# Moving the first two feed-forward pairs' weight preparation, products and table loads in a one-core decoder layer

## The chip, the cores and the metric

The kernel is one program on one core of one Trainium2 chip. The metric is the device time of one execution in microseconds (us), the median of several runs. TensorE (PE) multiplies, VectorE (DVE), ScalarE (ACT) and GpSimd (POOL) do elementwise work, and SyncE (SP) issues the weight transfers from HBM. Each engine works through its own queue in order, and semaphores tie the queues together.

## The reference

One decoder layer for 512 prompt tokens and 64 sample tokens, 576 in all. Behind the three attention-like branches it computes:

```python
mix = (g[:, :, 0] * (o_sw @ lw['w_up_sw']) + g[:, :, 1] * (o_h @ lw['w_up_hg']) + g[:, :, 2] * (o_m @ lw['w_up_mx']))
h = layer_norm(ALPHA * x + mix @ lw['w_o'], lw['ln1_w'], lw['ln1_b'])
ff_gate, ff_up = jnp.split(h @ lw['w_ffn_in'], 2, axis=-1)
y = layer_norm(ALPHA * h + (jax.nn.silu(ff_gate) * ff_up) @ lw['w_ffn_out'], lw['ln2_w'], lw['ln2_b'])
```

D_MODEL is 1024, the hidden width 2816, all numbers are float32.

## The kernel before

**Tiles.** Activations lie transposed: channels on the 128 partitions in eight tiles, 576 tokens on the free axis in two halves of 288. A float32 product is made of three reduced-precision ones: each operand is split into a high part (`x_hi`, `w_hi`, made by an ACT copy) and a low part (`x_lo`, `w_lo`, the rest, made by a DVE subtraction), and PE adds hi*lo, lo*hi and hi*hi. An output tile of 128 channels by one token half takes 8 x 3 = 24 matmuls (L835 to L837).

**Order.** `schedule()` writes one list of steps (`SCHEDULE`); every engine walks it and does its own part of each step. The instructions of one engine therefore run in the order of that list, and a step placed early in the list blocks what is placed behind it until its operands are there.

**The stages around the change.** (1) The output projection `o`: 16 output tiles, halves in the order (0,0), (0,1), (1,0) ... (7,0), (7,1), (6,1) ... (1,1), with 14 loads of 512 KB, one for each new tile. Raw weights go through four buffers (`w_raw`); SP may issue the load of unit u when unit u-4 is used up (L1242, L1243). DVE finishes each output tile as `pre_norm` (L1892, L1895), POOL adds up the tiles of a half for the mean (L1412). (2) LayerNorm 1, one token half after the other: PE takes the mean (L1212, L1214), DVE subtracts it (`center`, L2288), ACT squares (L1784), PE sums, ACT computes Ln and Exp (L1789, L1792), DVE scales (`norm`, L2297), ACT writes `x_hi` (L1799), DVE `x_lo` (L1995). (3) The first two hidden tiles by ordinary products, in the order fg(0,0), fu(0,0), fg(1,0), fg(0,1), fu(0,1), fg(1,1), fu(1,0), fu(1,1), where fg is the gate part, fu the up part, and the brackets hold the hidden tile and the token half. These outputs rotate through PSUM banks 0, 1 and 2, so each must be read out before the third one after it can start. The gate is made of an ACT Tanh (L1502) and a DVE multiplication (L1851), which frees the bank; the hidden tile by DVE L1874. (4) The other 20 hidden tiles as "pairs" of gate and up weights: a Strassen-like scheme that replaces 8 block products by 7, named P1 to P7 (12 matmuls each, L926 to L929). P1, P2 and P3 take activations as they are; P5, P6, P7 and P4 take sums of them (`x_sum`, made in four steps `x_sums`, L1905 to L1919, with low parts by L1927). For each pair the weights are loaded (`up_weights`, `gate_weights`, L1250, L1253), combined on DVE (`combine` S1, S3, S2, S4, L1949), copied to high parts on ACT (`pair_hi`, L1472) and given low parts on DVE (`pair_lo`, L1965). ACT snapshots partial products (`snap`), DVE adds them (`sum`, L1974, L1981, L1988), ACT applies Silu (L1672), DVE multiplies (L2212, L2217).

**Where the pairs stand.** For pair q the products stand at `7 * q` plus the numbers of `PRODUCT_AT`, everything else at `7 * q` plus those of `BESIDE_AT`; the preparation of pair 0 stands between the steps of stage 3. ACT's function tables hold one set of functions at a time; a change of set is an ACT_TABLE_LOAD, which the compiler puts in front of the instruction that needs it.

```python
PRODUCT_AT = {"P5": 0, "P1": 2, "P2": 4, "P3": 5, "P6": 6, "P7": 8, "P4": 10}
```

Of the kernel before, what the change touches and what calls it, by code (L numbers as in the profile page):

```python
# [131 lines left out]
]  # L132
EARLY_HI = range(FIRST_PAIR, FIRST_PAIR + 6)
# [93 lines left out]
def schedule():  # L227
# [206 lines left out]
def build_decoder_layer(nc, a, outs_):  # L434
    ctx = ExitStack()
    with ctx:
# [340 lines left out]
        SILU = ("hq", "hg", "fg")  # L777
# [456 lines left out]
        def _(sp):  # L1234

            sp.dma_start(IDENT[:], a["c_ident"]).then_inc(ident_in, 16)
            for i in range(2):
                sp.dma_start(MX[i][:], a["mem_prompt"][P * i:P * i + P, :]).then_inc(memx_in[i], 16)
            for u in range(UNIT2):
                if u >= NRAW:  # L1240
                    unit_used(sp, u - NRAW)
                for dst, src in unit_source(u):  # L1242
                    sp.dma_start(dst, src).then_inc(raw_in[u % NRAW], 16)  # L1243
# [1143 lines left out]
```

## Time and profile before

| | us |
|---|---|
| median of 3 runs | 1121.41 (1120.8 to 1123.62) |
| the profiled execution, its own time | 1119.84 |
| its span in the trace | 1118.0 |
| PE busy | 1049.8 (94%) |
| DVE busy | 732.3 (65%) |
| ACT busy | 452.3 (40%) |
| POOL busy | 200.7 (18%) |

The profile comes from one execution. The span runs from its first to its last instruction; its own time is 1.84 us longer. All places in the trace are given in us from the start of the span.

### The profile page before, as it was taken

How to read it: one execution, taken by the hardware profiler on the slowest of the kernel's cores; microseconds unless marked ns; L12 is line 12 of the kernel's file. 1: busy time of each engine (PE TensorE's matmuls, PEld its weight loads, DVE VectorE, ACT ScalarE, POOL GpSimd, SP SyncE). 2: the span in 40 equal slices, each digit the busy share in tenths (PEclk: the TensorE clock that was granted, in tenths of full speed). 3: DMA queues.
4: the chain of work that ended last, by engine and by line, in shares of the span. 5: the costliest groups of instructions: out<-in, count | busy, mean ns of one | idle time of the engine just before them, and what ended most of it. 6: DMA issues, size and time to landing. Idle time of an engine off the chain costs nothing.

```text
span 1118.0 us, 19606 instructions
## 1 busy us (share of the span) xinstructions
PE 1049.8 (94%) x7854; PEld 1010.6 (90%) x7854; DVE 732.3 (65%) x1112; ACT 452.3 (40%) x860; POOL 200.7 (18%) x261
## 2 busy tenths in 40 slices
PE   5799999998999998899999998979999999999994
PEld 5799888987999997888999997879999999999994
DVE  3932377335678989973656579798888787723346
ACT  3633355442245454322522235555545454511221
POOL 3502000011146564463000024000000000000004
PEclk9999899999999999999999999999999999999997
DMA  8436111124321121143223246012323232422432
GB/s 257 119 115 225 39 57 58 57 94 146 121 76 53 43 61 54 57 117 101 77 76 94 86 143 189 1 57 78 112 79 111 81 109 65 134 72 85 133 102 91
DMA packets 167512, 106.87 MB, mean 96 GB/s; under 512 B 12072, under 2 KB 161248, under 8 KB 167408
## 3 DMA queue, kind: packets, MB, share of 16 engines
q1 hardware_dynamic: 161584, 85.01, 26.4%
q0 software_dynamic: 5184, 18.26, 5.1%
q10 hardware_dynamic: 656, 2.36, 0.6%
q8 instruction: 63, 1.03, 0.4%
q14 instruction: 25, 0.20, 0.1%
HBM read 99.65 MB, written 6.95 MB: 95 GB/s over the span
## 4 chain that ended last, share of the span: by engine, by line
PE 74%; DVE 15%; issue 3%; ACT 3%; DMA 1%; POOL 1%; SPq 1%; DVEq 0%; ACTq 0%; POOLq 0%
PE bank L835 12%; PE bank L836 11%; PE bank L837 11%; PE bank L926 6%; PE bank L928 6%; PE bank L929 6%; PE bank L883 3%; PE bank L881 3%; PE bank L882 3%; PE bank L1088 2%; DMA w_raw<-in_w_mem_kv 1%; PE bank L1071 1%; DVE decay_q L2085 1%; DVE a_masked L2098 1%; PE bank L1114 1%
## 5 line engine op out<-in xcount | busy, mean ns | idle before, releaser
L835 PE MATMUL bank<-x_lo,w_hi 128*128 128x288 f32 x864 | 267.4, 310 | 4.5 <-DVE x_lo L1995 2.3
L836 PE MATMUL bank<-x_hi,w_lo 128*128 128x288 f32 x864 | 256.5, 297 | 0.0
L837 PE MATMUL bank<-x_hi,w_hi 128*128 128x288 f32 x864 | 256.3, 297 | 0.0
L835 PEld LDWEIGHTS bank<-x_lo,w_hi 128*128 128x128 f32 x864 | 164.5, 190 | 13.1 <-issue 8.4
L836 PEld LDWEIGHTS bank<-x_hi,w_lo 128*128 128x128 f32 x864 | 164.5, 190 | 0.2
L837 PEld LDWEIGHTS bank<-x_hi,w_hi 128*128 128x128 f32 x864 | 164.0, 190 | 0.0
L750 DVE TENSOR_TENSOR w_lo<-w_raw,w_hi 128x1024 fp32r<-128x1024 f32 x66 | 86.0, 1306 | 66.4 <-ACT w_hi L1472 66.1
L1472 ACT ACTIVATE w_hi<-w_raw 128x1024 fp32r<-128x1024 f32 x88 | 92.5, 1054 | 63.5 <-PE bank L837 35.8
L926 PE MATMUL bank<-x_sum_lo,pair_hi 128*128 128x288 f32 x320 | 94.8, 296 | 5.5 <-DVE hidden L1874 1.8
L929 PE MATMUL bank<-x_sum_hi,pair_hi 128*128 128x288 f32 x320 | 94.4, 295 | 0.0
L750 DVE TENSOR_TENSOR w_lo_out<-w_raw_out,w_hi_out 128x1024 fp32r<-128x1024 f32 (+1 forms) x30 | 35.3, 1178 | 70.3 <-ACT w_hi_out L1472 70.1
L883 PE MATMUL bank<-hidden_hi,w_hi_out 128*128 128x288 f32 x264 | 77.9, 295 | 0.0
L881 PE MATMUL bank<-hidden_lo,w_hi_out 128*128 128x288 f32 x264 | 77.9, 295 | 0.0
L882 PE MATMUL bank<-hidden_hi,w_lo_out 128*128 128x288 f32 x264 | 77.9, 295 | 0.0
L926 PE MATMUL bank<-x_lo,pair_hi 128*128 128x288 f32 x240 | 70.6, 294 | 2.3 <-DVE weight_sums_lo L1965 2.3
L929 PE MATMUL bank<-x_hi,pair_hi 128*128 128x288 f32 x240 | 70.7, 294 | 0.0
L750 POOL TENSOR_TENSOR w_lo<-w_raw,w_hi 128x1024 fp32r<-128x1024 f32 x22 | 55.9, 2539 | 81.2 <-ACT w_hi L1472 81.2
L1472 ACT ACTIVATE w_hi_out<-w_raw_out 128x1024 fp32r<-128x1024 f32 (+1 forms) x30 | 29.6, 987 | 92.9 <-PE bank L883 81.0
L926 PEld LDWEIGHTS bank<-x_sum_lo,pair_hi 128*128 128x128 f32 x320 | 60.1, 188 | 6.5 <-issue 5.0
L929 PEld LDWEIGHTS bank<-x_sum_hi,pair_hi 128*128 128x128 f32 x320 | 60.3, 188 | 0.0
L835 PE MATMUL bank<-branch_lo,w_hi 128*128 128x288 f32 x192 | 60.0, 313 | 0.0
L1354 POOL TENSOR_TENSOR decay<-hb 128x128 f32<-128x128 f32 (+1 forms) x124 | 51.7, 451 | 39.4 <-DVE decay_q L2085 32.8
(319 smaller groups left out, 2621.4 us busy)
## 6 DMA issues: line engine op xcount, KB each, us to landing
w_raw<-in_w_in SPq DMA_DIRECT2D x46, 512.0 KB, 3.8
up_weights<-in_w_ffn_in SPq DMA_DIRECT2D x20, 512.0 KB, 3.8
gate_weights<-in_w_ffn_in SPq DMA_DIRECT2D x20, 512.0 KB, 5.0
w_raw_out<-in_w_ffn_out SPq DMA_DIRECT2D x20, 512.0 KB, 3.5
w_raw<-in_w_o SPq DMA_DIRECT2D x14, 512.0 KB, 3.4
w_raw<-in_w_mem_kv SPq DMA_DIRECT2D x8, 512.0 KB, 6.2
mem_ring<-in_mem_k_s POOLq DMA_DIRECT2D x8, 512.0 KB, 5.7
mem_ring<-in_mem_v_s POOLq DMA_DIRECT2D x8, 512.0 KB, 4.1
```

The costliest lines, as they stand in the source:

```text
L750: eng.tensor_tensor(lo_of_unit(u)[:, 0:n, :], raw_of(u)[:, 0:n, :], f32(hi_of_unit(u)[:, 0:n, :]), ALU.subtract).then_inc(w_lo_pool if u i ...
L835: pe.matmul(bank[:, 0:n], wh, lo, start=(i == 0), stop=False)
L836: pe.matmul(bank[:, 0:n], wl, hi, start=False, stop=False)
L837: mm = pe.matmul(bank[:, 0:n], wh, hi, start=False, stop=(i == len(parts) - 1))
L881: pe.matmul(bank[:, 0:TH], wh, lo, start=(i == 0), stop=False)
L882: pe.matmul(bank[:, 0:TH], wl, hi, start=False, stop=False)
L883: mm = pe.matmul(bank[:, 0:TH], wh, hi, start=False, stop=(i == len(parts) - 1))
L926: pe.matmul(bank[:, 0:TH], wh, xl[:, k, :], start=(first and k == 0), stop=False, skip_group_check=True)
L928: pe.matmul(bank[:, 0:TH], wl, xh[:, k, :], start=False, stop=False, skip_group_check=True)
L929: mm = pe.matmul(bank[:, 0:TH], wh, xh[:, k, :], start=False, stop=(k == KH - 1), skip_group_check=True)
L1354: pool.tensor_tensor(level_view(e[:, i, 0:w], m), v, v[:, :, m - 1:m].to_broadcast([P, w // (2 * m), 2 * m]), ALU.subtract)
L1472: return act.activation(dst, src, ACT.Copy)
```

## The change

- SP: the two loads of pair 0 are issued in front of the fifth `w_o` load, those of pair 1 in front of the tenth (`FIRST_PAIRS_AT`); before, all pair loads stood behind the last load of stage 3.
- The preparation of pair 0 (`combine`, `pair_hi`, `pair_lo`) moves beside outputs (3,0) to (7,0) of the `o` stage, except `pair_lo` A1, which stands behind `center` of the second half; the combines of pair 1 follow there, and `pair_hi` A0 of pair 1 beside (4,1).
- A one-element Ln (`ln_table`) is put at the start of the `o` stage and again behind (3,1).
- The gates of stage 3 become one ACT Silu that reads the bank and frees it (`gate_act`), at places of its own in the list: all four behind `norm` of the second half. `hidden_out` takes the place of DVE L1874.
- The low parts of the sums become steps of their own (`x_low`).
- The products of pairs 0 and 1 get a hand-written order (`FIRST_PRODUCTS`, `FIRST_BESIDE`): P1 and P2 of both pairs first.

```diff
+FIRST_PRODUCTS = [{"P1": 0, "P2": 1, "P5": 4, "P3": 5, "P6": 6, "P7": 8, "P4": 10},
+                  {"P1": 2, "P2": 3, "P5": 7, "P3": 9, "P6": 11, "P7": 15, "P4": 17}]
...
+    beside_o = {
+        (3, 0): [("combine", "S1", 0)],
+        (4, 0): [("combine", "S3", 0), ("combine", "S2", 0), ("pair_hi", "S1", 0), ("pair_hi", "A0", 0)],
+        (5, 0): [("combine", "S4", 0), ("pair_lo", "S1", 0)],
+        (6, 0): [("pair_hi", "S24", 0), ("pair_lo", "A0", 0), ("pair_hi", "A1", 0)],
+        (KT - 1, 0): [("pair_lo", "S24", 0)],
+        (4, 1): [("pair_hi", "A0", 1)],
+    }
+    steps.append(("ln_table",))
     for c, half in halves_order(O_TAIL):
         out(("o", c, half), extras=extras.get((c, half), ()))
         summed()
         pending.append(mean(1, O_TAIL, half, c))
+        steps += beside_o.get((c, half), [])
         if (c, half) == (KT - 1, 1):
             steps += [("center", 1, 0), ("fold", 1)]
+        if (c, half) == (KT - 5, 1):
+            steps.append(("ln_table",))
 
     first = ffn_order(0)
     out(first[0])
     summed()
-    steps.append(("center", 1, 1))
+    steps += [("center", 1, 1), ("pair_lo", "A1", 0), ("combine", "S1", 1), ("combine", "S3", 1), ("combine", "S2", 1),
+              ("combine", "S4", 1)]
     late = [out(first[1], late="all")]
-    steps += [("var", 1, 1), ("norm", 1, 1)]
+    steps += [("var", 1, 1), ("norm", 1, 1), ("gate_act", 0, 0), ("x_sums", 0), ("hidden_out", 0, 0)]
     late.append(out(first[2], late="all"))
-    steps += [("x_sums", 0), ("combine", "S1", 0), ("combine", "S3", 0)]
+    steps += [("gate_act", 1, 0), ("x_sums", 1)]
     out(first[3])
...
+            o_unit = OUTS["o", 0, 0][0][0]
+            FIRST_PAIRS_AT = (o_unit + 4, o_unit + 9)
...
+                if u in FIRST_PAIRS_AT:
+                    sp.wait_ge(mix_split, 2 * KT)
+                    load_pair(FIRST_PAIRS_AT.index(u))
...
+            def gate_act(idx, half):
+                key = "fg", idx, half
+                b = main_bank(key)
+                act.wait_ge(out_ready, OUT_NO[key] + 1)
+                if idx == 0:
+                    act.wait_ge(ln_lo[half], KT)
+                act.activation(SG[2 * idx + half][:], BANK[b][:, 0:TH], ACT.Silu).then_inc(bank_free[b], 1)
...
+                elif what == "ln_table":
+                    act.activation(LBT[:, 8:9], EPS[:, 0:1], ACT.Ln)
```

SP's queue in the `o` stage. `w_raw_51` to `_54` are the four raw buffers, `up_weights_168` and `gate_weights_166` the weights of pair 0. Before:

```order
L1243 DMA w_raw_53<-in_w_o 128x8x128 [waits out_ready]
L1243 DMA w_raw_54<-in_w_o 128x8x128 [waits out_ready]
L1243 DMA w_raw_51<-in_w_o 128x8x128 [waits out_ready]
L1243 DMA w_raw_52<-in_w_o 128x8x128 [waits out_ready]
L1243 DMA w_raw_53<-in_w_o 128x8x128 [waits out_ready]
L1243 DMA w_raw_54<-in_w_o 128x8x128 [waits out_ready]
```

And now:

```order
L1285 DMA w_raw_53<-in_w_o 128x8x128 [waits out_ready]
L1285 DMA w_raw_54<-in_w_o 128x8x128 [waits out_ready]
L1285 DMA w_raw_51<-in_w_o 128x8x128 [waits out_ready]
L1285 DMA w_raw_52<-in_w_o 128x8x128 [waits out_ready]
L1270 DMA up_weights_168<-in_w_ffn_in 128x8x128 [waits mix_split,out_ready]
L1273 DMA gate_weights_166<-in_w_ffn_in 128x8x128
L1285 DMA w_raw_53<-in_w_o 128x8x128
```

The fifth `w_o` load now stands behind two other transfers of the same size.

DVE's queue beside outputs (4,0) and (5,0) of the `o` stage. Before:

```order
L750 TENSOR_TENSOR w_lo_55<-w_raw_51,w_hi_60 128x1024 [waits w_hi]
L1892 SCALAR_TENSOR_TENSOR pre_norm<-x_lo,bank 128x288 [waits out_ready]
L1895 SCALAR_TENSOR_TENSOR pre_norm<-x_hi,pre_norm 128x288 [waits bank_free2]
L750 TENSOR_TENSOR w_lo_56<-w_raw_52,w_hi_61 128x1024 [waits w_hi]
L1892 SCALAR_TENSOR_TENSOR pre_norm<-x_lo,bank 128x288 [waits out_ready]
L1895 SCALAR_TENSOR_TENSOR pre_norm<-x_hi,pre_norm 128x288 [waits bank_free0]
```

And now:

```order
L775 TENSOR_TENSOR w_lo_55<-w_raw_51,w_hi_60 128x1024 [waits w_hi]
L1928 SCALAR_TENSOR_TENSOR pre_norm<-x_lo,bank 128x288 [waits out_ready]
L1931 SCALAR_TENSOR_TENSOR pre_norm<-x_hi,pre_norm 128x288 [waits bank_free2]
L1994 TENSOR_TENSOR up_weights_168<-gate_weights_166,up_weights_168 128x512 [waits combined,gate_in0]
L1994 TENSOR_TENSOR weight_sums_171<-weight_sums_171,gate_weights_166 128x512
L775 TENSOR_TENSOR w_lo_56<-w_raw_52,w_hi_61 128x1024 [waits w_hi]
L1928 SCALAR_TENSOR_TENSOR pre_norm<-x_lo,bank 128x288 [waits out_ready]
L1931 SCALAR_TENSOR_TENSOR pre_norm<-x_hi,pre_norm 128x288 [waits bank_free0]
L1994 TENSOR_TENSOR weight_sums_171<-gate_weights_166,weight_sums_171 128x512 [waits combined]
L2010 TENSOR_TENSOR weight_sums_lo_178<-weight_sums_171,pair_hi_164 128x512 [waits combined,pair_hi]
```

Combines and a low part of pair 0 stand between the output tiles.

ACT's queue from the gate fg(0,0) to the gate fg(1,0); `gate_77` is that of fg(0,0), `gate_78` first holds the reciprocal deviation of the second token half. Before:

```order
L1502 ACTIVATE gate_77<-bank 128x288 [waits ln_lo0,out_ready]
L1784 ACTIVATE squares<-pre_norm 128x288 [waits centered,var_ready]
L1784 ACTIVATE squares<-pre_norm 128x288 [waits centered] x6
L1784 ACTIVATE squares<-pre_norm 128x288 [waits bank_free6]
L1789 ACT_TABLE_LOAD
L1789 ACTIVATE gate_78<-bank,eps 128x288 [waits var_ready]
L1792 ACT_TABLE_LOAD
L1792 ACTIVATE gate_78<-gate_78 128x288 [waits bank_free5]
L1799 ACTIVATE x_hi<-pre_norm,vectors 128x288 [waits ln_scaled] x8
L1502 ACTIVATE gate_79<-bank 128x288 [waits out_ready]
```

And now:

```order
L1826 ACTIVATE squares<-pre_norm 128x288 [waits centered,var_ready]
L1826 ACTIVATE squares<-pre_norm 128x288 [waits centered] x6
L1826 ACTIVATE squares<-pre_norm 128x288 [waits bank_free6]
L1831 ACTIVATE gate_78<-bank,eps 128x288 [waits var_ready]
L1834 ACT_TABLE_LOAD
L1834 ACTIVATE gate_78<-gate_78 128x288 [waits bank_free5]
L1841 ACTIVATE x_hi<-pre_norm,vectors 128x288 [waits ln_scaled] x8
L1541 ACT_TABLE_LOAD [waits ln_lo0]
L1541 ACTIVATE gate_77<-bank 128x288 [waits out_ready]
L1504 ACTIVATE x_sum_hi<-x_sum 128x1152 [waits x_sum]
L1541 ACTIVATE gate_79<-bank 128x288 [waits out_ready]
```

The read-out of fg(0,0) moved from ahead of the squares to behind the eight `x_hi` and a table load.

## Rows read from the trace of the kernel before

**Rows 1.** The page: busy time, share of the span, and instructions.

```profile
PE 1049.8 (94%) x7854; PEld 1010.6 (90%) x7854; DVE 732.3 (65%) x1112; ACT 452.3 (40%) x860; POOL 200.7 (18%) x261
```

**Rows 2.** Windows: PE, PEld, DVE, ACT, POOL busy, PEclk, DMA share, GB/s.

```profile
650.00:660.00 10.00, 10.00 (x77) 10.00 (x77) 7.66 (x10) 3.18 (x3) 2.41 (x3) 1.00 0.56 167
...
680.00:690.00 10.00, 9.23 (x63) 8.20 (x62) 9.88 (x20) 6.02 (x11) 1.29 (x2) 1.00 0.73 210
...
730.00:735.00 5.00, 2.73 (x21) 2.52 (x20) 5.00 (x5) 3.26 (x5) 0.00 (x0) 1.00 0.26 75
```

**Rows 3.** PE timeline: start, us, engine, line, operation, [idle before <-releaser].

```profile
725.52 0.29 PE L837 MATMUL bank<-x_hi,w_hi 128*128 128x288 f32 x1
...
727.58 0.37 PE L926 MATMUL bank<-x_sum_lo,pair_hi 128*128 128x288 f32 x1 [1.77 <-DVE hidden L1874]
...
734.85 0.37 PE L926 MATMUL bank<-x_lo,pair_hi 128*128 128x288 f32 x1 [2.27 <-DVE weight_sums_lo L1965]
...
742.75 0.37 PE L926 MATMUL bank<-x_sum_lo,pair_hi 128*128 128x288 f32 x1 [1.05 <-issue]
...
752.36 0.30 PE L926 MATMUL bank<-x_sum_lo,pair_hi 128*128 128x288 f32 x1
```

**Rows 4.** DMA issues, windows 640.8:641.5, 684.5:685.5, 686.1:687; last column us to landing.

```profile
w_raw<-in_w_o SPq DMA_DIRECT2D x1, 512.0 KB, 3.4
...
w_raw<-in_w_ffn_in SPq DMA_DIRECT2D x1, 512.0 KB, 3.8
...
gate_weights<-in_w_ffn_in SPq DMA_DIRECT2D x1, 512.0 KB, 6.8
```

**Rows 5.** Timeline of DVE in the `o` stage and the first LayerNorm half.

```profile
642.28 1.59 DVE L750 TENSOR_TENSOR w_lo<-w_raw,w_hi 128x1024 fp32r<-128x1024 f32 x1 [0.37 <-ACT w_hi L1472]
...
664.31 3.01 DVE L2288 TENSOR_TENSOR pre_norm<-pre_norm,bank 128x288 f32<-128x288 f32 x8
...
675.87 1.83 DVE L750 TENSOR_TENSOR w_lo<-w_raw,w_hi 128x1024 fp32r<-128x1024 f32 x1
...
682.70 1.36 DVE L2297 SCALAR_TENSOR_TENSOR pre_norm<-pre_norm,vectors,gate 128x288 f32<-128x288 f32 x3
```

**Rows 6.** Timeline of DVE: combines and low parts of pairs.

```profile
735.75 0.69 DVE L1949 TENSOR_TENSOR weight_sums<-up_weights 128x512 f32<-128x512 f32 x1
...
739.65 1.22 DVE L1965 TENSOR_TENSOR gate_weights_lo<-gate_weights,pair_hi 128x1024 fp32r<-128x1024 f32 x1
...
747.86 0.45 DVE L2217 TENSOR_TENSOR hidden<-gate,bank 128x288 f32<-128x288 f32 x1
...
749.93 0.69 DVE L1965 TENSOR_TENSOR weight_sums_lo<-weight_sums,pair_hi 128x512 fp32r<-128x512 f32 x1
```

**Rows 7.** Timeline of ACT.

```profile
676.36 1.28 ACT L1789 ACT_TABLE_LOAD   x1
...
702.26 0.50 ACT L1789 ACTIVATE gate<-bank,eps 128x288 f32<-128x288 f32 x1 [2.74 <-PE bank L1226]
...
702.78 1.28 ACT L1792 ACT_TABLE_LOAD   x1
...
710.70 0.39 ACT L1502 ACTIVATE gate<-bank 128x288 f32<-128x288 f32 x1
...
742.26 0.39 ACT L1472 ACTIVATE gate<-bank 128x288 f32<-128x288 f32 x1
```

**Rows 8.** PE timeline: the second half's mean, and the ends of fg(1,0) and fg(0,1).

```profile
692.43 1.30 PE L1212 MATMUL bank<-exp,ones 128*128 128x288 f32 x2 [2.07 <-POOL exp L1412]
...
705.09 0.30 PE L837 MATMUL bank<-x_hi,w_hi 128*128 128x288 f32 x1
...
712.55 0.37 PE L836 MATMUL bank<-x_hi,w_lo 128*128 128x288 f32 x1
```

**Rows 9.** Windows with the lower clock, columns as in rows 2.

```profile
692.50:695.50 3.00, 3.00 (x9) 2.43 (x10) 2.37 (x6) 0.22 (x1) 0.00 (x0) 0.50 1.17 290
...
709.50:712.50 3.00, 2.99 (x12) 2.53 (x11) 3.00 (x8) 1.27 (x3) 0.00 (x0) 0.50 0.00 0
```

More of the change, by code:

```diff
@@ L132 @@
 ]
+FIRST_PRODUCTS = [{"P1": 0, "P2": 1, "P5": 4, "P3": 5, "P6": 6, "P7": 8, "P4": 10},
+                  {"P1": 2, "P2": 3, "P5": 7, "P3": 9, "P6": 11, "P7": 15, "P4": 17}]
+FIRST_BESIDE = [
+    {("snap", "s1"): 1.05, ("sum", "C11"): 2.1, ("pair_silu", 0): 2.5, ("snap", "s5"): 5.05},
+    {("snap", "s1"): 3.05, ("sum", "C11"): 4.1, ("pair_silu", 0): 11.4, ("snap", "s5"): 8.05,
+     ("snap", "s2"): 12.02, ("sum", "C12"): 12.4, ("pair_silu", 1): 12.75},
+]
 EARLY_HI = range(FIRST_PAIR, FIRST_PAIR + 6)
@@ L140, in pair_steps @@
     for q in range(PAIRS):
-        steps += [(7 * q + at, ("product", name, q)) for name, at in PRODUCT_AT.items()]
-        steps += [(7 * q + at, (what, which, q)) for at, what, which in BESIDE_AT
-                  if q or what not in ("pair_hi", "combine", "pair_lo")]
+        first = q < len(FIRST_PRODUCTS)
+        products = FIRST_PRODUCTS[q].items() if first else [(name, 7 * q + at) for name, at in PRODUCT_AT.items()]
+        steps += [(at, ("product", name, q)) for name, at in products]
+        for at, what, which in BESIDE_AT:
+            if first and what in ("pair_hi", "combine", "pair_lo"):
+                continue
+            moved = FIRST_BESIDE[q] if first else {}
+            steps.append((moved.get((what, which), 7 * q + at), (what, which, q)))
         if FIRST_PAIR + q in EARLY_HI:
@@ L1234, in _, with load_pair @@
         def _(sp):
[L1236 to L1243, printed above, removed]
             w_ffn = a["w_ffn_in"].rearrange("(k p) n -> p k n", p=P)
-            sp.wait_ge(mix_split, 2 * KT)
-            for q in range(PAIRS):
+            o_unit = OUTS["o", 0, 0][0][0]
+            FIRST_PAIRS_AT = (o_unit + 4, o_unit + 9)
+            def load_pair(q):
                 c0 = (FIRST_PAIR + q) * P
@@ L1253, in _ @@
                 sp.dma_start(A0[q % 2][:], w_ffn[:, :, c0:c0 + P]).then_inc(gate_in[q % 2], 16)
+            sp.dma_start(IDENT[:], a["c_ident"]).then_inc(ident_in, 16)
+            for i in range(2):
+                sp.dma_start(MX[i][:], a["mem_prompt"][P * i:P * i + P, :]).then_inc(memx_in[i], 16)
+            for u in range(UNIT2):
+                if u >= NRAW:
+                    unit_used(sp, u - NRAW)
+                if u in FIRST_PAIRS_AT:
+                    sp.wait_ge(mix_split, 2 * KT)
+                    load_pair(FIRST_PAIRS_AT.index(u))
+                for dst, src in unit_source(u):
+                    sp.dma_start(dst, src).then_inc(raw_in[u % NRAW], 16)
+            for q in range(2, PAIRS):
+                load_pair(q)
             for u in range(UNIT2, len(UNITS)):
@@ L1497, in main @@
                     act.wait_ge(out_ready, no + 1)
-                    if kind == "fg" and idx == 0:
-                        act.wait_ge(ln_lo[half], KT)
-                    if kind in ("fg", "gate0", "gate1", "gate2"):
+                    if kind in ("gate0", "gate1", "gate2"):
                         wait_gate_free(key)
@@ L1662, in _ @@
                     copy(TSH[:, i], TS[:, i]).then_inc(x_sum_hi, 1)
+                elif what == "ln_table":
+                    act.activation(LBT[:, 8:9], EPS[:, 0:1], ACT.Ln)
+                elif what == "gate_act":
+                    gate_act(*rest)
                 elif what == "pair_hi":
@@ L1869, in main @@
                         dve.tensor_tensor(mix, mix, gate, ALU.add).then_inc(gate_used, 1)
-                elif kind == "fu":
-                    dve.wait_ge(out_ready, OUT_NO[key] + 1)
-                    gate = SG[2 * (idx % 2) + half][:]
-                    out_saved(dve, ("fg", idx, half))
-                    dve.scalar_tensor_tensor(out=HID[idx][:, cols], in0=gate, scalar=0.5, in1=bank, op0=ALU.mult,
-                                             op1=ALU.mult).then_inc(bank_free[b], 1)
                 elif kind == "y":
@@ L2199, in _ @@
                     x_sums(rest[0])
+                elif what == "x_low":
+                    x_low(rest[0])
+                elif what == "hidden_out":
+                    hidden_out(*rest)
                 elif what == "combine":
```

30 lines of the change are left out of this document (17 added, 13 removed).

## The prediction

> **What bounds the kernel now.** The page comes first: PE is busy for 94% of the span, every other engine far less [rows 1], so only what makes PE wait, or run at the lower clock, costs time. The PE timeline shows where it waits near the change. Stage 3 ends with the matmul at 725.52; the products of pairs 0 and 1 then start after holes, four in all, the first at 727.58 and the last at 742.75 [rows 3]. From there PE runs without a hole, a product of 12 matmuls taking 1.59 us, and the thirteenth product, P5 of pair 2, starts at 752.36 [rows 3]. Twelve products are 19.1 us of the 26.7 between 725.65 and 752.36: the holes hold **7.6 us**. Their releasers are DVE instructions (a hidden tile, low parts of weights) and a snapshot that ACT makes late, at 742.26 [rows 3, 7]. This is what the change can take away.
>
> Next, the DVE windows ahead of it. In the `o` stage DVE works 7.66 of 10 us; from 680 to 690 it works 9.88 of 10 [rows 2], and its norm at 682.70 [rows 5] is the last step of that chain. What comes late on DVE before that stretch comes out late behind it. Last, ACT: its place in the list decides when banks come free.
>
> **1. Loads in the `o` stage.** The fifth `w_o` load feeds the `w_lo` at 642.28 [rows 5]; less ACT's copy (1.06) and the handovers it landed at 641.1, and less its 3.4 us [rows 4] it was issued at 637.65. It will now stand behind two transfers of its own size. In the burst from 685 on, the first load landed 3.8 us after its issue and the third 6.8 after its own, 1 us later: 7.8 from the first issue, or 2 us for each transfer added [rows 4]. At that rate this load takes 3.4 + 4.0 = 7.4; the ends are 6.6 and 7.8. The weights are there at 645.1 and `w_lo` starts near 646.2. DVE stands idle until then. PE needs the tile at 647.2 and loses under 1 us, which is inside the delay that follows.
>
> **2. Preparation of pair 0 beside it.** From 646.2 DVE has, up to `center`: six `w_lo` at 1.15 start to start (an operation of that size takes 1.22 alone [rows 6]), seven output tiles at 0.95, four combines (2.8) and three low parts (0.6 + 1.15 + 1.15) [rows 6]: 19.2 us. Five POOL sums run beside it. The `w_lo` at 642.28 took 1.59 and one in the saturated stretch 1.83, against 1.22 alone [rows 5, 6], so a POOL sum costs DVE 0.36 to 0.6: 1.8 to 3.0, I take 2.4. `center` starts at 646.2 + 19.2 + 2.4 = 667.8 instead of 664.31 [rows 5], **3.5 late**. Bounds: 2.0 (landing at 644.3, 0.36 a sum) and 4.5. The mean on PE waits for tile (7,0) on DVE, 1 to 2 us later than before; that lies inside the same delay. From there the list has the same DVE work as before until the second `center`, so the delay goes through whole. The rest of the preparation (a low part and four combines, 4 us) lies in DVE's wait between the second `center`, over before 698, and the second norm, which starts when the Exp behind the load at 702.78 is done, near 704.5 [rows 7]: free.
>
> **3. Ln table ahead.** The load at 676.36 goes [rows 7], but DVE reaches norm only at 682.70 [rows 5], 2.8 us after its operand, so nothing is won; the second `ln_table` puts a load and a tiny activation (1.5) ahead of the next `w_hi`, against 1.28 saved: +0.2. The Ln load of the second half was hidden already: behind it ACT waits 2.74 us for PE, until 702.26 [rows 7]. The Exp load at 702.78 stays on the chain. Terms 1 to 3: **+3.7**.
>
> The rule that speaks here is in the Trainium skill, ScalarE: Activation LUTs, section Table sets: the hidden batching unit: Ln followed by Exp needs one table load, since one set holds both. The trace disagrees: there is a load between the Ln at 702.26 and the Exp [rows 7]. By the rule the second half's Exp load would go as well; I carry it as a rival.
>
> **4. Gates behind norm.** The fourth tile of stage 3, fg(0,1), goes into the bank of fg(0,0). ACT freed it long before; now it does so behind the eight `x_hi`. Before, the instruction behind the last of these started at 710.70 [rows 7]. Now a Silu table load stands there (1.28 like the others), then the gate (0.4): the bank is free at 712.4, and fg(0,1) starts at 712.45. Before, PE went on to it from 705.09, paced by `x_lo`, and ended it at 712.68 [rows 8]. At full clock 24 matmuls take 3.2: end 715.65, 3.0 later. And PE has then been idle for 7.2 us. Twice in this stage, after a wait of 2.07 us [rows 8] behind matmuls paced by `x_lo`, and after such paced matmuls alone, the granted clock was 0.50, which is 1.2 GHz, for 3.4 us with the edges [rows 9]; a matmul then starts each 0.24 us instead of 0.133. I expect the same at the restart: 14 matmuls at 0.107 more, 1.5. Ends: nothing, and all 24 slow (2.6). Sum **+4.5** (3.0 to 5.6). The low stretch of before inside this tile needs no correction, as 712.68 contains it.
>
> The Trainium skill, TensorE: Matmul & The Clock Gate, section HAM oscillation, says that waits between groups of matmuls make each group restart cold. By it the term is 4.5, without it 3.0.
>
> **5. Holes of the pairs.** Everything that made the four holes is now done earlier: at the end of stage 3 DVE holds only sums and low parts that are due later than their products, P1 and P2 need no sums, and the four of them cover 6.4 us. The 7.6 go. One new hole comes: P3 of pair 0 directly behind P5 in the same bank, with ACT's snapshot between. A snapshot started at 742.26 released PE at 742.75 [rows 3, 7]; with the last matmul's run-out and the semaphore that is 0.7. **-6.9** (-5.5 to -7.6).
>
> **6. DVE behind it.** P4 of pair 0 now stands eleventh instead of ninth, P5 of pair 2 thirteenth as before. Behind P4 DVE does the hidden half (0.45), combine S4 and the low part of S1, on which P5 of pair 2 waits; before, this was ready at 750.6 for 752.36 [rows 3, 6]. Now it starts two products later: 0.2 + 0.5 + 0.6 + 0.7 = 2.0 against the 1.6 of the one product between: 0.4 late. Then a `sum` C12, three low parts (3.4), `hidden_lo` (0.7) and C22 stand ahead of P4 of pair 1, some 5.5 us for 4.8: about 1.1 more. **+1.5** (0 to 2.5).
>
> Nothing behind pair 2 changes. **Sum:** 3.7 + 4.5 - 6.9 + 1.5 = **+2.8**: 1122.6 on the profiled execution's 1119.84, which stands 1.6 below the median; on the median, **1124.2**.
>
> **The rivals.** *Absorbed:* the `o` stage takes the preparation with a delay of 2 us at most, and term 6 is nil: 2.2 + 4.5 - 6.9 = -0.2, 1121. For it: DVE has 2.3 us in 10 free there [rows 2]. Against: it must first stand idle for the late load. *Faster:* moreover the burst lands quickly and leaves 1 us, and PE restarts at full clock: 1 + 3.0 - 7.6 = -3.6, 1117.8. For it: the holes of rows 3 brought no fall, the granted clock there is 1.00 [rows 2]. Against: the idle time here is more than three times as long. *Slower:* the clock falls once more, at the mean or at fg(0,0), which the delay lengthens (1.5), all of fg(0,1) runs slow (+1.1), the delay is 4.5 (+0.8), term 6 is 2.5 (+1): +7.2, 1128.6. It decides from two of these together. *Not what it says:* the low parts of pair 1, now behind a `w_lo` whose `w_hi` waits behind the late gate of fg(0,1), are late again for P1 of pair 1, and half the holes return: +3 on mine, 1127. *One set for Ln and Exp:* the rule's result, 1.3 less than mine, 1122.9.
>
> **How the numbers follow.** Forecast 0.45, absorbed 0.15, faster 0.12, slower 0.17, not what it says 0.08, one set 0.03. Runs of this kernel tell about 0.3% (3.4 us) from no change: below 1118.0 is faster, above 1124.8 slower. Faster: 0.10. Slower: the two slower cases and a third of the forecast's own spread of +/-2, 0.39. Same: 0.51. The range leaves out the faster case and half the slower one: 1119.3 to 1128.6.
>
> **What would show it.** The fifth `w_o` `w_hi` near 645 and `center` of the first half near 668; PE idle for some 7 us before the fourth tile of stage 3, released by ACT's gate, and a PEclk of 0.50 behind it; no hole between the eight tiles and the first five products; P5 of pair 2 starting near 755 (752.36 before). The forecast is wrong if fg(0,1) starts at the first `x_lo`, if DVE still has idle time ahead of the first `center`, or if holes with a low part as releaser remain among the products.

## The result and the profile after

| | before | after |
|---|---|---|
| median, us | 1120.25 (1114.53 to 1123.72, 20 runs) | 1122.65 (1120.76 to 1127.28, 20 runs) |
| the profiled execution, us | 1119.84 | 1122.74 |
| its span, us | 1118.0 | 1120.9 |

The ratio of after to before is 1.0028, with a 95% interval of 1.0017 to 1.0039: the changed kernel is 3.1 us slower (1.9 to 4.4). The forecast was +2.8.

The first line of the page of after hardly differs from [rows 1]: PE is busy for the same 1049.8 us, and what has moved is seen only in its timeline and its clock.

```profile
PE 1049.8 (94%) x7854; PEld 1013.4 (90%) x7854; DVE 727.8 (65%) x1108; ACT 453.8 (40%) x862; POOL 205.4 (18%) x261
```

The chain runs from the loads over ACT and DVE to PE. First ACT in the `o` stage, then around the second norm; the columns are start, duration, engine, line, operation, and in brackets the idle time before it with what ended it.

```profile
645.31 1.06 ACT L1504 ACTIVATE w_hi<-w_raw 128x1024 fp32r<-128x1024 f32 x1 [6.59 <-DMA w_raw<-in_w_o]
...
663.75 1.06 ACT L1504 ACTIVATE w_hi<-w_raw 128x1024 fp32r<-128x1024 f32 x1 [3.48 <-DMA w_raw<-in_w_o]
...
705.24 0.50 ACT L1831 ACTIVATE gate<-bank,eps 128x288 f32<-128x288 f32 x1 [3.56 <-PE bank L1251]
705.76 1.28 ACT L1834 ACT_TABLE_LOAD   x1
...
713.79 1.28 ACT L1541 ACT_TABLE_LOAD   x1
715.08 0.41 ACT L1541 ACTIVATE gate<-bank 128x288 f32<-128x288 f32 x1
```

Two `w_o` loads arrive late, not one: the fifth (645.31) behind the loads of pair 0, and the tenth (663.75) behind those of pair 1. Between Ln and Exp there is a table load, as before [rows 7]. The gate of fg(0,0) stands behind the eight `x_hi` and a table load of its own.

DVE, with the first `center` (L2337) and the second norm (L2346):

```profile
646.40 1.23 DVE L775 TENSOR_TENSOR w_lo<-w_raw,w_hi 128x1024 fp32r<-128x1024 f32 x1 [4.66 <-ACT w_hi L1504]
...
664.84 1.23 DVE L775 TENSOR_TENSOR w_lo<-w_raw,w_hi 128x1024 fp32r<-128x1024 f32 x1 [2.27 <-ACT w_hi L1504]
...
668.83 1.54 DVE L2337 TENSOR_TENSOR pre_norm<-pre_norm,bank 128x288 f32<-128x288 f32 x4
...
707.53 1.38 DVE L2346 SCALAR_TENSOR_TENSOR pre_norm<-pre_norm,vectors,gate 128x288 f32<-128x288 f32 x3 [2.47 <-ACT gate L1834]
```

The row at 646.40 was at 642.28 before, and `center` at 668.83 was at 664.31 [rows 5]: 4.1 and 4.5 later. In the window of the `o` stage whose twin stands in [rows 2] DVE now works 9.91 of 10 us instead of 7.66:

```profile
650.00:660.00 10.00, 10.00 (x78) 10.00 (x77) 9.91 (x13) 5.33 (x6) 3.84 (x4) 1.00 0.59 166
```

PE, with all its waits over 0.2 us between the second mean and P2 of pair 2, and the start of the variance's matmuls (701.16):

```profile
696.94 0.72 PE L1237 MATMUL bank<-exp,ones 128*128 128x288 f32 x2 [2.08 <-POOL exp L1446]
...
701.16 1.13 PE L1251 MATMUL bank<-squares,ones 128*128 128x288 f32 x4
...
715.54 0.61 PE L860 MATMUL bank<-x_lo,w_hi 128*128 128x288 f32 x1 [7.19 <-ACT gate L1541]
...
742.14 0.40 PE L951 MATMUL bank<-x_lo,pair_hi 128*128 128x288 f32 x1 [0.50 <-ACT exp L1504]
...
754.04 0.37 PE L951 MATMUL bank<-x_sum_lo,pair_hi 128*128 128x288 f32 x1 [0.44 <-DVE weight_sums_lo L2010]
...
759.94 0.40 PE L951 MATMUL bank<-x_sum_lo,pair_hi 128*128 128x288 f32 x1 [0.90 <-DVE hidden L2033]
```

The four holes of [rows 3] (idle time of PE ahead of a product) are gone. In their place stand the wait of fg(0,1) (7.19) and three short ones: P3 of pair 0, the sixth product, behind its snapshot (0.50), P5 of pair 2 (0.44) and P4 of pair 1 (0.90). The clock, in the columns of [rows 2]: the stretch that was at 0.50 behind the mean before [rows 9] is at 1.00, and there is a low one behind the long wait.

```profile
692.50:695.50 3.00, 2.17 (x12) 1.71 (x12) 2.96 (x7) 2.51 (x4) 0.41 (x1) 1.00 0.78 207
713.00:720.00 7.00, 4.46 (x18) 4.46 (x19) 4.91 (x11) 4.86 (x6) 0.00 (x0) 0.51 0.00 0
720.00:722.00 2.00, 2.00 (x16) 2.00 (x16) 0.00 (x0) 0.99 (x2) 0.00 (x0) 1.00 0.00 0
```

### The profile page after: what moved, and what is told of

The parts are those of the page before. It is cut to its first block, busy times and chain, and to the rows that moved or that the text cites. A ratio compares the mean times of both kernels' runs of the same rounds, so it can differ in the third digit from the quotient of the medians.

```text
span 1120.9 us, 19606 instructions
## 1 busy us (share of the span) xinstructions
PE 1049.8 (94%) x7854; PEld 1013.4 (90%) x7854; DVE 727.8 (65%) x1108; ACT 453.8 (40%) x862; POOL 205.4 (18%) x261
## 4 chain that ended last, share of the span: by engine, by line
PE 75%; DVE 12%; ACT 4%; issue 3%; DMA 3%; POOL 1%; SPq 1%; DVEq 0%; ACTq 0%; POOLq 0%
PE bank L860 12%; PE bank L861 12%; PE bank L862 11%; PE bank L951 7%; PE bank L954 6%; PE bank L953 6%; PE bank L908 3%; PE bank L906 3%; PE bank L907 3%; PE bank L1113 2%; DMA w_raw<-in_w_mem_kv 1%; DMA w_raw<-in_w_o 1%; DVE decay_q L2130 1%; PE bank L1096 1%; ACT w_hi L1504 1%
```

## The experiments

All kernels are compared with the kernel before on the same chip. Because the traces differ by some 5 us before the `o` stage begins, places are compared by the **stretch** from the first matmul on `mix` to P2 of pair 2, which is 127.5 us before (631.19 to 758.73) and 130.6 after (631.03 to 761.64). A ratio of 1.0028 less one of 0.9988, for instance, is 0.0040 of 1120, or 4.5 us; the intervals of two such ratios together leave some 2 us each way on such a difference. Two traces of the changed kernel give stretches of 130.6 and 130.0, so less than some 0.6 us isn't read from one trace against another.

**The loads alone.** The kernel before, with the pair loads where the change has them.

```diff
+            FIRST_PAIRS_AT = (o_unit + 4, o_unit + 9)
...
+                if u in FIRST_PAIRS_AT:
+                    sp.wait_ge(mix_split, 2 * KT)
+                    load_pair(FIRST_PAIRS_AT.index(u))
...
```

> The kernel before, with SP's loads alone moved as in the change (pair 0 ahead of the fifth w_o load, pair 1 ahead of the tenth); preparation, gates, table loads and products are those of before. Theory (transfers): the tenth w_o load lands near 663.6, its w_lo starts at 664.8, so the first center starts near 668, 3.5 to 4 us late, with no added work on DVE; the time is 2 to 3 us above the kernel before. Rival (DVE work): DVE catches up, center starts before 665.5 and the time is that of before within 0.5 us.

Measured: 1123.42 us, ratio 1.0031 (1.0014 to 1.0049), stretch 130.9. Timelines of ACT and DVE:

```profile
649.22 1.06 ACT L1481 ACTIVATE w_hi<-w_raw 128x1024 fp32r<-128x1024 f32 x1 [7.38 <-DMA w_raw<-in_w_o]
...
666.70 1.06 ACT L1481 ACTIVATE w_hi<-w_raw 128x1024 fp32r<-128x1024 f32 x1 [6.84 <-DMA w_raw<-in_w_o]
...
670.73 1.55 DVE L2297 TENSOR_TENSOR pre_norm<-pre_norm,bank 128x288 f32<-128x288 f32 x4
```

This `o` stage began at 634.15, so `center` comes 36.6 us after its start instead of 33.1: 3.5 late without any preparation work beside it. The delay reaches the end whole (3.4 in the stretch, 3.5 in the time, where 2 to 3 were expected). Twice ACT waits some 7 us for a `w_o` load.

**The loads ahead of SP's wait.** The changed kernel, with the pair loads issued before SP waits for the raw buffer, not behind that wait. Those of pair 1 also stand two `w_o` loads further on, ahead of the wait for the twelfth and no longer in front of the tenth.

```diff
-            FIRST_PAIRS_AT = (o_unit + 4, o_unit + 9)
+            FIRST_PAIRS_AT = (o_unit + 4, o_unit + 11)
...
-                if u >= NRAW:
-                    unit_used(sp, u - NRAW)
                 if u in FIRST_PAIRS_AT:
                     sp.wait_ge(mix_split, 2 * KT)
                     load_pair(FIRST_PAIRS_AT.index(u))
+                if u >= NRAW:
+                    unit_used(sp, u - NRAW)
```

> The changed kernel, but the two loads of pair 0 are issued as soon as the mix is done, ahead of SP's wait for the fifth w_o buffer, and those of pair 1 ahead of the wait for the twelfth, so that no w_o load stands behind them. Theory (the late w_o loads make the delay of the first center, 668.83 against 664.31): the w_hi with a DMA as releaser near 645 and 663.8 go back to 641.2 and 658, the first center starts at 664.7 to 665.5, and the kernel is 2.5 to 3.5 us faster than the changed one. Rival (DVE's added work makes it): center still starts after 667 and the gain is under 1 us.

Measured: 1119.28 us, ratio 0.9991 (0.9975 to 1.0007), stretch 126.5: 4.1 us less than the changed kernel, where 2.5 to 3.5 were expected. Its `o` stage began at 632.55. One window of it, then rows of ACT, SP and DVE:

```profile
650.00:660.00 10.00, 10.00 (x78) 10.00 (x77) 9.93 (x13) 6.48 (x8) 3.32 (x3) 1.00 0.56 168
```

```profile
644.35 1.06 ACT L1504 ACTIVATE w_hi<-w_raw 128x1024 fp32r<-128x1024 f32 x1 [4.11 <-DMA w_raw<-in_w_o]
```

```profile
658.73 0.58 SPq L1270 DMA_DIRECT2D up_weights<-in_w_ffn_in  x1
```

```profile
666.15 2.27 DVE L2337 TENSOR_TENSOR pre_norm<-pre_norm,bank 128x288 f32<-128x288 f32 x6
```

`center` comes 33.6 us after the start: the loads and the whole preparation of pair 0 together delay it by 0.5 us. The late `w_o` loads make the delay: alone they cost 3.5 us of the 4.5, and without most of their lateness only 0.5 is left. The expectation had the fifth load back at its old place, and it isn't there: ACT copies it 11.8 us after the start of the stage, against 14.3 in the changed kernel (645.31) and 10.0 before:

```profile
641.19 1.06 ACT L1472 ACTIVATE w_hi<-w_raw 128x1024 fp32r<-128x1024 f32 x1 [2.31 <-DMA w_raw<-in_w_o]
```

The loads of pair 1 go out later here than in the changed kernel, 26.2 us after the start (658.73) and not 23.4 (654.44). So what cured the tenth `w_o` load may be that pair 1 moved two loads back, and not its place ahead of the wait; no run separates the two.

**The gate out of its bank.** The changed kernel, but ACT copies fg(0,0) to SBUF at the old place, and applies Silu to the copy at the new one.

```diff
+                elif key == ("fg", 0, 0):
+                    act.wait_ge(out_ready, no + 1)
+                    act.wait_ge(ln_lo[0], KT)
+                    copy(SG[0][:], bank).then_inc(bank_free[b], 1)
...
+                if (idx, half) == (0, 0):
+                    out_saved(act, key)
+                    act.activation(SG[0][:], SG[0][:], ACT.Silu).then_inc(silu_tanh, 1)
+                    return
...
```

> The changed kernel, but ACT copies the output fg(0,0) out of its bank at the old place in the list (ahead of the squares of the second half) and applies Silu to the copy at the new place; nothing else is different. Theory (the bank of fg(0,0) is what holds PE for 7.2 us): fg(0,1) starts at the first x_lo near 708 and is paced to about 715.7 instead of 720.7, no wait of PE with the gate as releaser is left, and the kernel is 4.5 to 5 us faster than the changed one, some 2 us below the one before. Rival (DVE's queue is late anyway, so the bank only hides it): PE waits later for w_lo or x_sum_lo instead, and the gain is under 1.5 us.

Measured: 1118.19 us, ratio 0.9988 (0.9972 to 1.0004), stretch 125.5: 4.5 us less than the changed kernel. PE timeline:

```profile
707.45 0.38 PE L860 MATMUL bank<-x_lo,w_hi 128*128 128x288 f32 x1 [1.12 <-DVE x_lo L2050]
...
714.22 0.40 PE L860 MATMUL bank<-x_lo,w_hi 128*128 128x288 f32 x1 [1.05 <-DVE hidden L1949]
```

The wait of 7.19 is 1.12 again, and fg(0,1) is paced by `x_lo` as before. The next tile, fu(0,1), now waits 1.05 for the hidden tile that reads fu(0,0) out of its bank.

**The old order of the products.** The changed kernel with `PRODUCT_AT` for pairs 0 and 1 too.

```diff
-        products = FIRST_PRODUCTS[q].items() if first else [(name, 7 * q + at) for name, at in PRODUCT_AT.items()]
+        products = [(name, 7 * q + at) for name, at in PRODUCT_AT.items()]
...
-            moved = FIRST_BESIDE[q] if first else {}
+            moved = {}
```

> The changed kernel with the product order, snapshots and sums of pairs 0 and 1 as in the kernel before (P5 of pair 0 first); the early preparation stays. Theory (the holes went because the preparation is early, not because sum-free products come first): no hole of more than 0.3 us among the first twelve products, and the holes of 0.50, 0.44 and 0.90 us that the new order makes are gone: 1.5 to 2 us faster than the changed kernel. Rival (the sums are late, so sum-free products are needed as cover): PE waits for x_sum_lo or a hidden tile ahead of P5, P6 or P7 of pair 0, 2 us or more slower than the changed kernel.

Measured: 1119.78 us, ratio 1.0004 (0.999 to 1.0019), stretch 128.1: 2.7 us less than the changed kernel. The products of pairs 0 and 1 run without a hole (windows, PE busy in the third column):

```profile
733.00:753.00 20.00, 20.00 (x153) 20.00 (x152) 13.89 (x19) 7.79 (x14) 0.00 (x0) 1.00 0.27 78
```

So the four holes go without the new order, and beside the early preparation that order only made three small ones. That it was the preparation which removed them is the likely reading (two of their four releasers were low parts of weights [rows 3]), but no run has it alone: the gates made by one ACT Silu and the low parts of the sums as steps of their own stayed in here too.

**Work for PE during the wait.** The changed kernel with 45 matmuls without use ahead of fg(0,1).

```diff
+                if key == ("fg", 0, 1):
+                    pe.wait_ge(bank_free[3], uses[3])
+                    for i in range(45):
+                        pe.matmul(BANK[3][:, 0:TH], WH[OUTS[key][0][0] % NHI][:, 0, :], XH[:, 0, 0:TH], start=True,
+                                  stop=True, skip_group_check=True)
```

> The changed kernel, with 45 matmuls without use put ahead of fg(0,1), into the fourth bank, which lies free there: TensorE has work for about 6 of the 7.2 us that it waits for the gate. fg(0,1) still starts when ACT has freed its bank. If the low clock behind the wait comes from the engine's idleness, the granted clock there is now 1.00 and fg(0,1) and what follows takes 1.5 to 2.2 us less (ratio to the kernel before near 1.001); the start of fg(0,1) is not moved. Rival: the clock falls there for another cause (it had already fallen 2 us before the restart, behind x_lo-paced matmuls), the low stretch stays 4 to 6 us long, and the time is that of the changed kernel, 1.0028.

Measured: 1121.21 us, ratio 1.0016 (1.0006 to 1.0027), stretch 128.2. Its PE timeline, then its windows:

```profile
716.24 0.40 PE L865 MATMUL bank<-x_lo,w_hi 128*128 128x288 f32 x1 [1.26 <-ACT gate L1546]
```

```profile
709.00:716.00 7.00, 5.98 (x46) 5.75 (x44) 7.00 (x17) 5.36 (x10) 0.00 (x0) 1.00 0.00 0
716.00:722.00 6.00, 5.76 (x43) 5.76 (x44) 3.48 (x7) 4.63 (x7) 0.00 (x0) 1.00 0.01 3
```

fg(0,1) starts 84.1 us after the first `mix` matmul (84.5 in the changed kernel), so the wait is as long. From there to P2 of pair 2 it takes 44.1 us instead of 46.1, and the clock is 1.00 throughout. The low clock behind the wait is caused by PE's idleness and costs 2.0 us in the trace; the medians give 1.3, with an interval on either ratio of about 1.2 us each way.

**Without the table loads ahead.** The changed kernel without its two `ln_table` steps.

```diff
-    steps.append(("ln_table",))
...
-        if (c, half) == (KT - 5, 1):
-            steps.append(("ln_table",))
```

> The changed kernel without its two steps that load the logarithm table ahead. By the prediction's third term this is worth nothing: the first Ln's load then lies in front of Ln, but DVE reaches the norm later than the exponential is there, and the second one is hidden in ACT's wait for TensorE; 0.2 us of the changed kernel, a ratio to the kernel before of 1.0026 to 1.0030. Rival: the loads ahead are worth one or both of 1.28 us, and the kernel without them is 1.3 to 2.5 us slower, 1.004 to 1.005.

Measured: 1122.53 us, ratio 1.0029 (1.0019 to 1.0040), that of the changed kernel (1.0028). ACT timeline of this run:

```profile
680.94 1.28 ACT L1828 ACT_TABLE_LOAD   x1
...
687.72 1.40 ACT L1838 ACTIVATE x_hi<-pre_norm,vectors 128x288 fp32r<-128x288 f32 x3 [2.27 <-DVE pre_norm L2343]
...
701.66 1.28 ACT L1828 ACT_TABLE_LOAD   x1
706.74 0.50 ACT L1828 ACTIVATE gate<-bank,eps 128x288 f32<-128x288 f32 x1 [3.80 <-PE bank L1248]
```

Both loads stand in front of their Ln again, and both are covered: behind the first ACT waits 2.27 us for DVE's norm, behind the second 3.80 us for PE. In this trace the clock fell behind the mean, from some place in the tile that follows it, and the stretch is 132.5; the median shows nothing of it. (The execution of this trace took 1124.52 us, 2.0 more than its kernel's median.)

**The changed kernel a second time.**

> The changed kernel, word for word, in a second execution that is profiled. In its first trace the low clock behind the mean, which the kernel before shows (692.5 to 695.6), is missing; the experiments show it in some kernels and not in others, with a wait of 2.06 to 2.08 us in all of them. If the change itself removes it (by the place of the wait among the other work), it is missing here too, and the second norm again comes 3.0 us late; if it comes and goes from execution to execution, this trace can show it, and the second norm then comes 4.5 us late, as the first center does. Either way the wait of 7.2 us and the low clock behind it are there.

Measured: 1122.6 us in one execution, stretch 130.0. Its PE timeline and windows:

```profile
696.87 0.72 PE L1237 MATMUL bank<-exp,ones 128*128 128x288 f32 x2 [2.07 <-POOL exp L1446]
```

```profile
692.50:695.50 3.00, 2.10 (x12) 1.63 (x12) 2.97 (x7) 2.43 (x3) 0.49 (x1) 1.00 0.75 201
713.00:720.00 7.00, 4.54 (x20) 4.55 (x21) 4.82 (x11) 4.85 (x6) 0.00 (x0) 0.52 0.00 0
```

The same picture, down to the second norm at 707.44: the low clock behind the mean is missing again. Of two traces of this kernel neither has it.

**The three edits together.** The copy of the gate, the earlier loads and the old order of the products.

> The changed kernel with three edits that have each been timed alone: fg(0,0) is copied out of its bank (gate_copy), the pairs' loads are issued ahead of the waits for the fifth and the twelfth output buffer (loads_early), and the products of pairs 0 and 1 stand in the old order (old_products). If the three act at different places, as I hold, the gains add: against the changed kernel (1.0028 of the one before) 4.5 + 4.1 + 2.7 = 11 us, a ratio near 0.993, 1112 to 1114 us; the stretch from the first mix matmul to the second product of pair 2, 127.5 us before and 130.6 after the change, should be near 120. Rival: they share one slack (what one gives the next finds already given, for example because DVE's chain through both norms sets the start of fg(0,1) whatever happens to the gate): then no more than the best of the three, a ratio of 0.997 to 0.999, stretch 125. The 1.05 us wait of fu(0,1) for the first hidden tile should be there in either.

Measured: 1113.72 us, ratio 0.9946 (0.9934 to 0.9959), stretch 122.1. Alone the three gave 4.5 + 4.1 + 2.7 = 11.3 us against the changed kernel, together they give 9.2, a difference that lies within the intervals of these ratios; in the stretches it is 11.7 and 8.5. Most of the single gains add, and the rival of a shared slack (0.997 to 0.999) is out. Its PE timeline and windows show most of what the stretch lacks:

```profile
690.64 1.30 PE L1237 MATMUL bank<-exp,ones 128*128 128x288 f32 x2 [2.06 <-POOL exp L1446]
...
696.29 4.04 PE L1251 MATMUL bank<-squares,ones 128*128 128x288 f32 x16
...
725.48 0.37 PE L951 MATMUL bank<-x_sum_lo,pair_hi 128*128 128x288 f32 x1 [1.08 <-DVE x_sum_lo L1982]
```

```profile
690.00:694.00 4.00, 3.36 (x11) 2.82 (x12) 2.98 (x6) 0.51 (x2) 0.50 (x1) 0.57 0.01 4
706.00:711.00 5.00, 4.62 (x19) 3.84 (x18) 5.00 (x12) 3.67 (x7) 0.00 (x0) 0.66 0.00 0
```

The low clock behind the mean is back. From the mean to the first matmul on `squares` PE takes 5.65 us (696.29 - 690.64) instead of 4.22 in the changed kernel (701.16 - 696.94), 1.4 more, behind the same wait of 2.06 to 2.08 us. And now that stage 3 ends early, the first sum of x is late for P5 of pair 0 by 1.1.

**The first gate by Tanh.** As `three`, but with fg(0,0) made by Tanh and two DVE operations at the old place, the first hidden tile ahead of the second norm, and the second `ln_table` left out.

```diff
-    steps += [("var", 1, 1), ("norm", 1, 1), ("gate_act", 0, 0), ("x_sums", 0), ("hidden_out", 0, 0)]
+    steps += [("hidden_out", 0, 0), ("var", 1, 1), ("norm", 1, 1), ("x_sums", 0)]
...
```

> As `three`, but fg(0,0) is not copied: its gate is worked by Tanh and two DVE operations at its old place, as in the kernel before, and the first hidden tile stands ahead of the second norm, so the second load of the Ln table ahead is left out. If fu(0,1) waits for the first hidden tile only because that tile stands behind the second norm, the 1.05 us wait is gone here and the kernel is 0.5 to 1 us faster than `three`; rival: the DVE work put ahead of the norm makes the norm and with it the x_lo of fg(0,1) later by its own 1 us, and the two are equal within 0.3 us.

Measured: 1113.58 us, ratio 0.9948 (0.9928 to 0.9968), stretch 122.6: equal to `three`. (One of its six runs took 3793.02 us, which nothing on record explains; the ratio leaves it out.) fu(0,1) starts without a wait, but it did nearly so in `three` (0.26), where the low clock inside fg(0,1) had covered it, and P5 of pair 0 now waits 1.99 us for its sum instead of 1.08. What one wait gave back the next took.

**One product changed.** As `three`, with P1 of pair 0 ahead of P5, and their snapshots with them.

```diff
-        products = [(name, 7 * q + at) for name, at in PRODUCT_AT.items()]
+        products = [(name, 7 * q + (at if q or name not in ("P1", "P5") else 2 - at)) for name, at in PRODUCT_AT.items()]
...
-            moved = FIRST_BESIDE[q] if first else {}
+            moved = {} if q else {("snap", "s1"): 1.05, ("snap", "s5"): 3.05}
```

> As `three`, but the first product of pair 0 that needs a sum of x (P5) changes places with the next (P1), which needs none; this is the idea of the change kept for a single product. If the new wait of 1.08 us in `three` is only for that sum, it goes and nothing takes its place: 1.1 us less than `three`, a ratio of 0.9936, the stretch from the first mix matmul to the second product of pair 2 at 121.0 us (122.1 in `three`). Rival: the low part behind it is as late and the wait moves on to the next product: no change to `three`, 0.9946.

Measured: 1112.14 us, ratio 0.9948 (0.9929 to 0.9968), stretch 122.3. The wait of 1.08 is gone, as the theory says, and still nothing is seen of it in the ratio or the stretch. Windows of this run:

```profile
690.00:694.00 4.00, 2.48 (x6) 1.94 (x7) 2.98 (x5) 0.19 (x1) 1.37 (x1) 0.61 0.02 4
694.00:698.00 4.00, 4.00 (x20) 4.00 (x19) 4.00 (x10) 2.93 (x8) 0.00 (x0) 0.54 0.00 0
706.00:711.00 5.00, 3.31 (x15) 2.17 (x15) 5.00 (x13) 3.38 (x8) 0.00 (x0) 1.00 0.00 0
```

Behind the mean the clock stays low for the whole tile here: 7.07 us from the mean to `squares` against 5.65 in `three`, 1.4 more than there; inside fg(0,1) it doesn't fall. Neither the theory nor its rival had that. The edit stands far behind this place in the program, and nothing in the trace links the two.

**Work for PE in the short waits.** As the last, with matmuls without use: 15 ahead of the mean, 8 ahead of fg(0,1), one ahead of each of its next six steps.

```diff
+            def filler(u, n):
+                pe.wait_ge(bank_free[3], uses[3])
+                for _ in range(n):
+                    pe.matmul(BANK[3][:, 0:TH], hi_of_unit(u)[:, 0, :], XH[:, 0, 0:TH], start=True, stop=True,
+                              skip_group_check=True)
...
+                    if key == ("fg", 0, 1) and i < 7:
+                        filler(u, 1 if i else 8)
...
+                        filler(u, 15)
...
```

> As `three_swap`, with matmuls without use into the fourth bank while TensorE waits: 15 ahead of the mean's wait for the sum, 8 ahead of the first x_lo of fg(0,1), and one ahead of each of the next six. In the trace of `three` the granted clock is 0.50 behind the mean (690.5 to 693.6) and in fg(0,1) (707.1 to 710.9). If too little work on TensorE is what lets it fall, both stretches are at 1.00 here and 2 to 2.8 us are saved: a ratio near 0.9915 and a stretch near 118.5 us. Rival: the clock falls all the same, or the matmuls without use delay the ones behind them by as much as they save: the time of three_swap, 0.993 to 0.995.

Measured: 1111.41 us, ratio 0.9941 (0.9919 to 0.9963), stretch 119.3, 3.0 less than the last. Windows:

```profile
690.00:694.00 4.00, 3.98 (x28) 3.59 (x26) 3.93 (x7) 1.80 (x3) 1.72 (x1) 1.00 0.20 50
694.00:698.00 4.00, 4.00 (x30) 3.79 (x29) 4.00 (x10) 2.94 (x8) 0.00 (x0) 1.00 0.01 4
706.00:711.00 5.00, 4.70 (x28) 3.52 (x27) 5.00 (x13) 3.69 (x6) 0.00 (x0) 1.00 0.00 0
```

In the trace the clock is 1.00 wherever it had fallen, and the mean-to-`squares` time is 4.24 us. In the medians only 0.7 us of the 3 are seen, less than the interval of either ratio (2.2 us each way): that the matmuls without use pay shows in the trace and stays open in the timed runs. The kernel is 6.6 us faster than the one before (4.1 to 9.1) and 9.7 faster than the changed one.

## Why the prediction was right, point by point

The sign, the size and the order of the terms held, one of them for another reason than the one given. Measured in the two traces:

| term | predicted | measured |
|---|---|---|
| 1 to 3: delay behind the second norm | +3.7 | +3.0 (4.5 at `center`, 1.5 of it given back by the clock) |
| 4: gates behind norm | +4.5 | +5.0 (from the last matmul of fg(1,0) to the end of fg(0,1) 12.8 us instead of 7.8, with 7.19 of waiting and 2.0 of low clock in it) |
| 5: holes of the pairs | -6.9 | -6.9 (7.6 gone, 0.7 for P3 behind P5) |
| 6: DVE behind it | +1.5 | +1.7 (0.6 at P5 of pair 2, 1.1 at P4 of pair 1) |
| sum | +2.8 | +2.8 |

P2 of pair 2 starts 2.9 us later in the trace of after than in that of before, the two profiled executions differ by 2.9 us, and the ratio gives 3.1. The forecast of the median, 1124.2, stood on the 1121.41 of three runs; that of 20 is 1120.25, so the measured 1122.65 is 1.5 below it, 1.2 of which is the kernel before. The interval of 1.9 to 4.4 us leaves out the rivals *absorbed* (-0.2) and *faster* (-3.6).

**Term 1** landed the fifth load at 645.1; ACT used it at 645.31. The two-transfers-in-front reading of [rows 4] was good to 0.2 us.

**Term 2** is the step that was wrong inside. It held DVE's added work to be what decides `center`: 19.2 us of it from 646.2 on. The tenth load, behind those of pair 1, was not in the sum. It came late in the same way, DVE stood idle for 2.27 us ahead of it, and `center` was 4.5 late, the upper bound, not 3.5. The work itself was put too high: from 646.40 to 668.83 DVE was busy for 19.9 us, not for 21.6. The two experiments on the loads turn the reason round: the loads without the work cost 3.5, and the work with the loads mostly in time 0.5.

**Term 3** was right: nothing is won by loading the table ahead, and the load between Ln and Exp stays. By the Trainium skill, ScalarE: Activation LUTs, section Table sets: the hidden batching unit, one set holds both functions; the traces here disagree, with an ACT_TABLE_LOAD of 1.28 us between the two in each kernel that was looked at. The rival that rested on it (*one set for Ln and Exp*) is out.

**The clock behind the mean** was not foreseen at all. The prediction let the 3 us of low clock [rows 9] stand, and "slower" had it fall once more; instead it vanished. That gave back 1.5 us: from the mean to the first matmul on `squares` PE took 4.22 us, and 5.75 before (692.43 [rows 8] to this row of the kernel before):

```profile
698.18 2.10 PE L1226 MATMUL bank<-squares,ones 128*128 128x288 f32 x8
```

So one error of +0.8 and one of -1.5 stand in the same term, and that the total comes out so near is luck in part: with the clock behind the mean as before, this sum would have come to some +4.3, an estimate, and that is still inside the range. In the loads alone, where the clock did fall behind the mean, a `center` 3.5 late came out as 3.4 in the stretch.

**Term 4** was 0.5 low, since the clock stayed at 0.50 for 4.4 us behind the restart and not for the 3.4 taken from [rows 9]. (A misreading of 0.2 stands in it too: in the kernel before, the last matmul of fg(0,1) started at 712.76, behind the row at 712.55 [rows 8], so the tile ended at 712.9 and not at 712.68.) The Trainium skill, TensorE: Matmul & The Clock Gate, section HAM oscillation, says that in a kernel whose groups of matmuls are short against the waits between them each group starts cold; for the wait of 7.19 the trace agrees, and filling the wait removes it. The waits it describes are longer than the 2.06 to 2.08 us ones of this series, behind which the clock was low in some kernels and not in others.

**Terms 5 and 6** held within 0.2. What the prediction didn't separate is who earned the 7.6. The old order of the products has no hole either with the preparation done early, so term 6 and the 0.7 of term 5 are the price of an order that bought nothing here: 2.4 us by the terms, 2.5 in the stretch, 2.7 by the medians.

Of the marks it named, the `w_hi` near 645, the idle time of 7 us released by the gate, the PEclk of 0.50, no hole between the eight tiles and the first five products, and P5 of pair 2 near 755 (754.04) came; `center` near 668 came at 668.83.

Two of the three signs that it set against itself came as well, although the number held. DVE still had idle time ahead of the first `center`: 4.66 us before the `w_lo` at 646.40, which term 1 itself had, and 2.27 us before the one at 664.84, which no term had. And a hole with a low part as releaser remains among the products, the 0.44 at P5 of pair 2, which term 6 had put at 0.4. Both signs were drawn wider than the prediction's own terms; only the 2.27 us tells of a mistake, that of term 2. The third sign stayed away: fg(0,1) starts behind ACT's gate and not at the first `x_lo`.

## What to carry to other kernels

An early load is not free because its queue has time: ask which load stands behind it, and whether the queue's own wait stands in front of both. With the loads of pair 0 issued before the wait for the next buffer, and those of pair 1 two loads further on, the first `center` was 0.5 us late, with both behind the wait 4.5. When an operation that frees a PSUM bank is moved for the sake of a table, count the tile that waits for the bank; a plain copy at the old place kept the gain. And test each part of a bundle alone: here one part most likely earned the gain (the preparation moved forward), two ate it (the place of the loads, the place of the gate), and the new order of the products had no hole left to remove and cost 2.7 us of its own.

## What the runs showed of the hardware

- **The low clock behind a short wait comes and goes.** With a wait of 2.06 to 2.08 us ahead of the mean, the granted clock behind it was 1.00 in both traces of the changed kernel and in those of four of its variants with one edit each, and 0.50 for 3 to 6 us in the kernel before, in the loads alone, in `three`, `three_tanh`, `three_swap` and, later in the tile, without the table loads. Behind the wait of 7.2 us it was low in every trace in which nothing filled it. What decides it for the short wait stays open: the two traces of the changed kernel agree, but the other kernels have one trace each, so whether it hangs on the kernel or on the single execution is not shown.
- **Filling a wait with matmuls keeps the clock up** in both kernels in which it was tried (2.0 us and 3.0 us in the traces). Their medians moved by less (1.3 and 0.7 us), but the intervals hold either figure; a single trace may overstate what the clock is worth.
- **A 512 KB load behind two others of its size** reached its user 4.1 us later than without them (the `w_lo` at 646.40 against 642.28 [rows 5]), some 2 us for each.
- **DVE's idle time in the `o` stage could be filled nearly whole.** It took 2.25 us more work in a window of 10 and stood at 9.91 busy, against 7.66 before [rows 2], and `center` moved by only 0.5 us when the loads were mostly in time.
